# A quarter of the weights' low halves computed on GpSimd (Pool) and the rest on VectorE

### What does this kernel compute?

```python
# block 1
proj = x @ w_in                                     # 1024 -> 11264
y_da, y_ret, y_mem = diff_attention(...), silu(r_g) * retention(...), memory_attention(...)
merged = sum over 3 branches of sigmoid(gate_logits + b_gate) * (y_branch @ w_branch[branch])
x = layer_norm(ALPHA * x + merged @ w_o)
for e in range(16):                                 # 16 experts, each 512 wide
    out += combine[:, e:e+1] * ((silu(t @ w1[e]) * (t @ w3[e])) @ w2[e])
x = layer_norm(ALPHA * x + out)
# block 2: two layers; mod vectors come from c and c_ctx through mod_w (1024 x 9216 each)
mod = silu(c) @ mod_w[i] + mod_b[i]
x = half_ffn(x); ctx = half_ffn(ctx)                # swiglu, 2816 wide, layer 0
x = layer_norm(ALPHA * x + gate * window_sink_attention(...))
x = half_ffn(x)
x = half_ffn(x)                                     # layer 1
x = layer_norm(ALPHA * x + gate * (fourier_mix(h) @ fourier_wo))
x = half_ffn(x)
```

### What was edited?

For pieces 3, 7, 11, ... (85 of the 342) the subtraction `raw - hi` is an instruction of Pool with a semaphore of its own; VectorE passes over these pieces. Pool's functions of the stages get a walk over the pieces with the same limits as VectorE's. The loader, TensorE and ScalarE wait for the same named events as before. Not shown: the two other stages (Features, Fourier) get such a walk too, and the stages that load a row (gates, keys and values, queries) go on to it after the row's load.

```diff
+    def lo_on_pool(self, n):
+        return n % 4 == 3
+
-    def split_lo(self, s, upto):
+    def split_lo(self, s, upto, pool=False):
 
         while s.next < min(upto, len(self.pieces)):
             n, used = s.next, self.pieces[s.next][1]
+            s.next += 1
+            if self.lo_on_pool(n) != pool:
+                continue
             s.wait_ge(("hi", n), ("used", n - SPLIT_SLOTS))
             s.then_inc(s.e.tensor_tensor(self.m["lo"][:, n % SPLIT_SLOTS, 0:used],
                                          self.m["raw"][:, n % RAW_SLOTS, 0:used],
                                          self.m["hi"][:, n % SPLIT_SLOTS, 0:used].bitcast(F32), ALU.subtract),
-                       "dve_lo", ("lo", n))
-            s.next += 1
+                       "pool_lo" if pool else "dve_lo", ("lo", n))
...
+    def pool(self, s):                                  # Rows
+        for c in range(len(self.weights)):
+            for part in range(2):
+                self.k.split_lo(s, self.n[c][part] + (1 if self.hold else SPLIT_SLOTS), True)
+                yield
...
     def pool(self, s):                                  # FeedForward
-        for what, _, _ in self.steps():
-            if what in ("early", "tick", "ending"):
+        for what, i, part in self.steps():
+            if what == "up":
+                self.k.split_lo(s, self.n_up[i, part] + SPLIT_SLOTS, True)
+            elif what == "down":
+                self.k.split_lo(s, self.n_down[i] + (1 if i == self.n - 1 and not self.ending else SPLIT_SLOTS), True)
+            elif what in ("early", "tick", "ending"):
                 yield what
```

More of the change, by code:

```diff
@@ L473, in pe, with pool @@
         s.mark((self.name, "pe"))
+    def pool(self, s):
+        for c in range(len(self.weights)):
+            for part in range(2):
+                self.k.split_lo(s, self.n[c][0] + SPLIT_SLOTS, True)
+                yield
     def act(self, s):
@@ L801, in pool @@
         s.dma(self.m["row_c"][:], bias.partition_broadcast(P), "ld_" + self.name, ("ld", self.name))
-        yield
+        yield from super().pool(s)
     def add(self, s, c, t, ps, done, bank):
@@ L1931, in pe, with pool @@
         s.mark((self.name, "pe"))
+        yield
+    def pool(self, s):
+        self.k.split_lo(s, self.n + SPLIT_SLOTS, True)
         yield
```

### What did one profiled run look like?

How to read it: one execution, slowest core, us unless ns; L and a number is a source line. 1 busy time by engine, 2 the same in 40 slices (tenths; PEclk the granted TensorE clock), 3 DMA queues, 4 the chain that set the end, 5 groups by cost and what they waited for, 6 DMA issues and landing times.

```text
span 2393.1 us, 26176 instructions
## 1 busy us (share of the span) xinstructions
PE 2241.9 (94%) x10494; PEld 1862.8 (78%) x10494; DVE 1559.8 (65%) x1995; ACT 1005.6 (42%) x1205; POOL 43.4 (2%) x86
## 2 busy tenths in 40 slices
PE   6999899889999999999998998799899989978997
PEld 6988688677878888887887887578788778867885
DVE  3455756678888777657776767755667665466444
ACT  4444544443343344344344334444444444434442
POOL 0000001000000000000000000000000000000000
PEclk9999799989999999999999999855799999989998
DMA  7364254557776777757785874400287655534551
GB/s 271 122 212 172 79 176 153 184 175 239 257 251 231 254 260 266 246 163 239 267 264 174 274 254 147 172 1 1 91 287 256 229 163 189 184 106 141 193 187 42
DMA packets 295767, 452.97 MB, mean 189 GB/s; under 512 B 12608, under 2 KB 191040, under 8 KB 295648
## 3 DMA queue, kind: packets, MB, share of 16 engines
q1 hardware_dynamic: 289360, 434.68, 54.0%
q0 software_dynamic: 5600, 14.48, 2.0%
q10 hardware_dynamic: 688, 2.16, 0.2%
HBM read 450.22 MB, written 1.05 MB: 189 GB/s over the span
## 4 chain that ended last, share of the span: by engine, by line
PE 76%; DVE 13%; ACT 4%; DMA 4%; issue 2%; SPq 0%; ACTq 0%; DVEq 0%
PE bank L1613 33%; PE bank L1640 16%; PE bank L412 12%; PE bank L468 5%; DMA b<-in_mod_w 4%; DVE lo L254 3%; PE bank L731 2%; DVE b L1450 2%; PE bank L1624 1%; PE bank L531 1%; ACT hi L245 1%; PE bank L771 1%; PE bank L322 1%; DVE bn L1028 1%; PE bank L772 1%
## 5 line engine op out<-in xcount | busy, mean ns | idle before, releaser
L254 DVE TENSOR_TENSOR lo<-raw,hi 128x2048 fp32r<-128x2048 f32 x342 | 779.2, 2285 | 370.6 <-ACT hi L245 367.7
L245 ACT ACTIVATE hi<-raw 128x2048 fp32r<-128x2048 f32 x342 | 651.0, 1909 | 367.6 <-PE bank L1640 251.4
L1613 PE MATMUL bank<-hi,xt_hi 128*128 128x512 f32 x1392 | 558.1, 401 | 10.4 <-DVE xt_lo L374 7.6
L1613 PE MATMUL bank<-hi,xt_lo 128*128 128x512 f32 x1392 | 547.6, 393 | 0.0
L1613 PE MATMUL bank<-lo,xt_hi 128*128 128x512 f32 x1392 | 547.1, 393 | 0.0
L1613 PEld LDWEIGHTS bank<-hi,xt_hi 128*128 128x128 f32 x1392 | 265.0, 190 | 65.1 <-issue 10.0
L1613 PEld LDWEIGHTS bank<-hi,xt_lo 128*128 128x128 f32 x1392 | 264.3, 190 | 57.4
L1613 PEld LDWEIGHTS bank<-lo,xt_hi 128*128 128x128 f32 x1392 | 265.2, 191 | 53.4 <-issue 0.5
L1640 PE MATMUL bank<-hi,ht_hi 128*128 128x512 f32 x696 | 222.6, 395 | 6.8 <-DVE ht_lo L1691 6.8
L1640 PE MATMUL bank<-lo,ht_hi 128*128 128x512 f32 x696 | 219.8, 392 | 0.0
L1640 PE MATMUL bank<-hi,ht_lo 128*128 128x512 f32 x696 | 219.2, 391 | 0.0
(11 more groups left out here) (291 smaller groups left out, 2579.5 us busy)
## 6 DMA issues: line engine op xcount, KB each, us to landing
raw<-in_ffn_wi SPq DMA_DIRECT2D x220, 512.0 KB, 4.9
b<-in_mod_w SPq DMA_DIRECT2D x144, 512.0 KB, 5.9
raw<-in_w SPq DMA_DIRECT2D x128, 512.0 KB, 4.5
raw<-in_ffn_wo SPq DMA_DIRECT2D x55, 1024.0 KB, 4.9
raw<-in_w_in SPq DMA_DIRECT2D x40, 1024.0 KB, 5.3
raw<-in_w SPq DMA_DIRECT2D x32, 1024.0 KB, 5.0
raw<-in_w_branch SPq DMA_DIRECT2D x12, 1024.0 KB, 5.1
raw<-in_w_mem_kv SPq DMA_DIRECT2D x8, 1024.0 KB, 7.5
```

The costliest lines, as they stand in the source:

```text
L245: s.then_inc(s.e.activation(self.m["hi"][:, n % SPLIT_SLOTS, 0:used], self.m["raw"][:, n % RAW_SLOTS, 0:used], ACT.Copy), "act_hi", ("hi", n))
L254: s.then_inc(s.e.tensor_tensor(self.m["lo"][:, n % SPLIT_SLOTS, 0:used], self.m["raw"][:, n % RAW_SLOTS, 0:used], self.m["hi"][:, n % SPLI ...
L1613: last = s.e.matmul(ps[:], a[:, kk, tok], b[:, j, :], start=(kk == 0 and p == 0), stop=(kk == KD - 1 and p == 2))
```

### How long did it take before?

| what | before |
|---|---|
| median of 3 runs | 2395.13 us |
| the profiled execution | 2396.4 us, its span 2393.1 us |
| TensorE (PE) busy | 2241.9 us, 94% of the span |
| VectorE (DVE) busy | 1559.8 us, 65% |
| ScalarE (ACT) busy | 1005.6 us, 42% |
| GpSimd (POOL) busy | 43.4 us, 2%, 86 instructions |
| the chain that ended last | PE 76%, DVE 13%, ACT 4%, DMA 4%, issue 2% |
| mean granted clock of TensorE | 0.938 of full |

### What was predicted before the run?

It took TensorE to bound most stages. About 8 us of VectorE-backlog waits regained, less about 3 us for later low halves at stage starts, gave some 5 us net: 2390 us, range 2379 to 2405.

### What happened to the run time?

Run time went up by 1.3%.

The changed kernel takes 2426.53 us (median of 4 runs, 2424.99 to 2428.32) against 2394.95 us of the kernel before (median of 4 runs here): ratio 1.0133, 95% interval 1.0115 to 1.0150. It is 32 us slower. The profiled execution's span grew from 2393.1 to 2423.2 us.

The account below looks back on a forecast made before the run.

Parts of the forecast that it names:

- about three pieces of slack: From 900 to 1000 us, a low half is due about three pieces after its slots come free; change buys nothing there.
- less than about 20 us: From 900 to 1000 us, Pool keeps up if one subtraction stays below this; TensorE has 100 us for some 18 pieces.
- the price of low halves that come later: At stage starts, low halves arriving later from Pool cost about 3 us, an estimate.
- the way to the other side: Experts' stage: Pool-VectorE slowdown and late modulation tiles lengthen VectorE's loop 5% over 300 us: 2410 us; slower by over 0.2%: 0.24.
- VectorE's backlog: Only where this holds TensorE up can gain come; in the experts' stage VectorE is busy 87.53 and 83.84 us of 100.
- a third of 24.1 us of such waits: Over the whole span, a shorter VectorE queue returns about a third of TensorE's 24.1 us of waits, 8 us.
- the three waits: TensorE's waits over the whole span: hidden tile 9.9 us, a low half 7.4, the turned tile's low half 6.8.
- 194 us of work off VectorE: On VectorE, 85 of 342 subtractions of 2285 ns go to Pool, 194 us of the 779.2.

### Why was the prediction wrong?

The main cause: the change made the kernel 32 us slower because Pool's low halves reach the loader's queue later and because Pool's reads hold VectorE up; the first cost some 27 us and the second some 22, against some 17 us of relief for VectorE. The queue works in order and waits for every low half before it reuses a raw slot. On Pool the low half takes 4.76 us in place of 2.29, so the queue and the modulation tiles standing in it (parts of `mod_w`, which VectorE multiplies beside the feed-forward stages) come later. That a late event hurts through the loader is shown by two runs in which VectorE made everything: with every fourth event some 3.9 us late for the loader alone the kernel took 2481.7 us, with the same lateness for TensorE alone 2404.0 us, against 2395. That the tiles matter is shown by the edit that loads them one place earlier in the queue: the changed kernel fell from 2426.5 to 2397.0 us with nothing else touched, and the wait of VectorE's two groups of modulation products for tiles from 134.5 us to under 1 us. The same edit took the kernel before to 2381.6 us, so 13 of these 30 us have nothing to do with Pool; with the tiles early in both kernels the change still costs 0.64%, some 15 us.

The sum, in parts of the kernel before's 2395 us (by the intervals of the runs each part is known to about 6 us either way):

- The relief of VectorE: minus 0.70%, some 17 us, measured with the low half left out and nobody waiting for it (ratio 0.9930). The loader, which was told at the high half there, may have a part in it.
- The lateness: plus 1.11%, some 27 us, the step from there to a Pool that is nearly as late as in the change but writes memsets and reads nothing (1.0041).
- The hold-ups of VectorE: plus 0.92%, some 22 us, the step from there to the change (1.0133).

Together plus 32 us. The hold-ups work through the queue too: with the tiles loaded one place ahead the same step, from memsets (0.9962) to the change (1.0010), is worth 0.48%, some 11 us, while VectorE's products are as long as ever, 959 ns in place of 750. With the tiles ahead, the lateness has no measurable price beyond the relief: the kernel before has 0.9946 there and the kernel with the memsets 0.9962, with overlapping intervals.

Point by point:

- The prediction gave TensorE about three pieces of slack, so that neither engine's speed would show, and let Pool keep up as long as one subtraction takes less than about 20 us. This step failed: Pool took 4.76 us, and the kernel lost. The slack was counted for TensorE alone, and for TensorE it is nearly true: 3.9 us of lateness there cost 0.43%. The other reader of the event, the loader, has no such slack where modulation tiles stand behind the weights, and the same lateness there cost 3.75%: VectorE waits for the tile, and the hidden tiles and low halves behind that wait keep TensorE waiting. That the queue would wait for Pool could have been foreseen from the loader's one line, `wait_ge(("lo", n - RAW_SLOTS))`.
- Its sum, which gave 2390 us, put the price of low halves that come later at 3 us, at the starts of stages alone, and had no term for hold-ups of VectorE. Measured, the lateness cost some 27 us and the hold-ups some 22.
- It named as the way to the other side that Pool and VectorE slow each other and that a late low half holds the queue and the tiles behind it. Both halves of it came. It was given 2410 us, 15 us for the experts' stage, and a slower kernel a chance of 0.24. For that stage the size was right: by the start times of matmuls TensorE loses 14 us from 487 to 800 us. It loses 13 us more up to 2183 us, mostly one to three at a time, and these were left out.
- It looked for the gain where VectorE's backlog holds TensorE up, pointed to the experts' stage, and expected a third of 24.1 us of such waits back, 8 us. The relief was there, some 17 us when it was free, but not in that form: with the low half left out the three waits came to 22.0 us, and TensorE was level with the kernel before at 1090 us, past the experts' stage. The size was too low, and it was not the term that decided.
- It took 194 us of work off VectorE; VectorE got 73 us lighter (1559.8 to 1486.9 us). The trace shows why: a product that starts 0.5 us after the start of a 4.56 us subtraction on Pool takes 4.61 us in place of 0.75. Where Pool wrote memsets and read nothing, no product took longer than 0.76 us. The Trainium skill, "SBUF — State Buffer", section "SBUF: two separate sides", says that Pool and VectorE share a pair of ports as an exclusive lock for a whole instruction, and that a VectorE instruction with two operands in SBUF is blocked by a Pool instruction that reads SBUF; the trace agrees.

Cutting Pool's subtraction into four left the time as it was (2429.6 us): VectorE's busy time fell by 28.6 us, but the low half on Pool took 5.74 us in place of 4.76.

What stays open: how the 13 us that the earlier tiles bring to the kernel before divide among its stages, and whether a fifth raw slot would free the loader from Pool; neither was tried. The runs that leave every fourth low half out also multiply by zeros there. With the tiles ahead their granted clock was 0.942 to 0.945, against 0.938 to 0.943 with all low halves; whether the zeros have a part in that, and so a small one in the sum, was not tested.

### What carries over to other kernels?

Before an operation moves to a slower engine, list everyone who waits for its event, not only the engine that needs the data: a load queue that works in order and waits for a buffer hands the delay on to the loads behind it, and 3.9 us of it on every fourth event cost 3.75% here, against 0.43% at the engine that needs the data. Pool is no free second VectorE: while its subtraction read SBUF, VectorE instructions with two SBUF operands stood still, and 121 of the 194 us moved came back. And a load that others wait for belongs ahead of loads that wait themselves: putting the modulation tiles one place forward gave 2381.6 us on the kernel before (ratio 0.9946), faster than both kernels and by one constant.

### What did the runs show of the hardware?

- The hold-up is all or nothing and by kind of operand. In the changed kernel 25 modulation products started with 0.42 to 4.56 us of a Pool subtraction still to run, and all 25 ended 0.55 us after it; the one other, with 0.15 us to run, kept its length. All 8 of VectorE's low halves that started so ended 2.15 us after Pool. The 51 instructions that started so and read a PSUM bank (the turned tile's low half `ht_lo` among them, mean 685 ns in both kernels) kept their length to within 10 ns, and so did two of the norm's statistics, which read one SBUF tile. But one operand in SBUF is no safe sign: three TENSOR_SCALAR products, from one SBUF tile and a column into another, were held too (mean of their group 479 to 803 ns).
- Either engine may wait for the other: VectorE's low halves have a median of 2287 ns and a longest of 6656 ns, Pool's a shortest of 4562, a median of 4608 and a longest of 6699 ns.

```profile
L260 DVE TENSOR_TENSOR lo<-raw,hi x257: 1225/2287/6656, 19.5 to 2385.0; 128x2048 fp32r<-128x2048 f32 x128, 128x1024 fp32r<-128x1024 f32 x1
...
L260 POOL TENSOR_TENSOR lo<-raw,hi x85: 4562/4608/6699, 24.9 to 2374.6; 128x2048 fp32r<-128x2048 f32 x85
```

These are the lines of the low half's tile in the kernel after: durations in ns, shortest, median and longest, then the first and last start in us. The Trainium skill, "GPSIMD Engine Reference", section 3.1, has 4497 ns against 2293 ns for a subtraction's sister, the addition of this size; the medians here agree within 3%.

- A Pool subtraction with one and the same tile as both inputs and output took 3600 ns (median), a fifth less than with three tiles.
- TensorE's busy time grew by 8.5 us with the same 10494 matmuls, while the mean granted clock of the profiled execution fell from 0.938 to 0.933. Where a held-up product delays a turned tile (`ht_lo`) that TensorE needs, the granted clock is 1.00 (2.4 GHz) from 716 to 727 us; TensorE then waits for 5.0 us, and from 731 to 740 us the mean is 0.63, most of it at the level of 1.2 GHz.
